# Prompt attention begun inside the norms before it, and softmax maxima and sums copied wide by GpSimd for two full-width products a block

## The chip, the cores and the metric

The kernel runs on one NeuronCore of one Trainium2 chip. The time is the device time of one execution in microseconds (us), measured from outside the profile; lower is better. A profiled execution gives, beside its time, a span (first to last recorded instruction) and a record of every instruction. The engines are named as the profile names them: PE is TensorE (PEld its weight loads), DVE is VectorE, ACT is ScalarE, POOL is GpSimd, SP is SyncE, which here only issues DMAs.

## The reference, cut to what matters

Two layers of a decoder are computed for 1024 prompt rows and 64 sample rows (8 sequences of 8), all in float32: RWKV-7 mixing and a gated ConvFFN, then dilated sliding-window attention and a second ConvFFN. The change touches the seam between the first ConvFFN and the attention, and the attention of the prompt rows.

```python
        x = x + rmsnorm(mo, g[1])
        hn = rmsnorm(x, g[2])
        fo, cs = conv_ffn(hn, ...)
        x = x + rmsnorm(fo, g[3])        # end of layer 0
    ...
        hn = rmsnorm(x, g[0])            # layer 1 begins
        mo, kvs = dilated_attention(hn, pos, bufs, at_wqkv[ib], at_wo[ib])

def dilated_attention(xn, pos, bufs, wqkv, wo):
    qkv = (xn @ wqkv).reshape(b, t, 3, N_GROUPS, ATT_HEADS, ATT_HEAD_DIM)
    for gi in range(N_GROUPS):           # (window, dilation) = (128,1), (512,4), (2048,16)
        q = rope(qkv[:, :, 0, gi], pos)
        k = rope(qkv[:, :, 1, gi], pos)
        v = qkv[:, :, 2, gi]
        o, lse = dilated_group_prompt(q, k, v, window, dil)   # banded softmax attention
        ...
    wts = jax.nn.softmax(jnp.stack(lses), axis=0)             # the three groups merged
    o = jnp.sum(wts[..., None] * jnp.stack(outs), axis=0)
```

## The kernel before, in words

Activations lie channel-major: 1088 rows (tokens) along the free axis, channels on the 128 partitions. The program is a series of blocks, each with one hand-written instruction list per engine and semaphores between them; between two blocks all engines meet. The order on each engine is the order in which its code calls the operations.

**The first ConvFFN's end (`tail`, layer 0).** The down projection runs in 8 units of 7 sub-products (a Strassen-like scheme, `seventh`, L430) and the two norms after it (that of the ConvFFN's output and the first of layer 1) run over four row blocks of 272, called 0 to 3. Blocks 0 and 1 lie beside the down projection; blocks 2 and 3 are left for the end. There ACT squares (L588), PE sums the squares over channels with a matrix of ones (`late_statistic`, L404, 8 matmuls a block), ACT takes the root (L567), DVE inverts it (L798) and scales the rows into `m.H` (`block_normed`, L826).

**Prompt attention (`prompt_attention`).** 12 slots, one for each pair of heads and group (4 pairs, 3 groups). Each slot has a preparation and 8 attention blocks of 128 queries. The preparation makes q and k by 7 sub-products for each half of the rows (P1 to P7, `part`, L2566, 4 matmuls each of 272 columns), v by a plain product over three row blocks (V0, V1, V2, `product`, L2545), rotates q and k (`rotate`, L2576 on PE; `turned`, L2763 to L2778 on DVE) and transposes v (L2587, for group 2 L2589). P6 and P7 need sums of weight quarters (POOL, L2524 to L2529) and, for all slots once, sums of row blocks of `m.H` (DVE, `sums_of_tokens`, L2738 to L2743). The preparation of slot s+1 is woven into the ten iterations of slot s (`advance`, by the table `STEPS`); that of slot 0 stands alone ahead of the loop.

**One attention block.** `scores` (L2618, contraction over 64 partitions, the two heads on two row halves of PE), bias and negated maximum on DVE (L2796, L2800), exp with its sum on ACT (L2701), transposes of the weights (`turn`, L2630), a copy by ACT (L2711), then `values`: products of v and the weights (L2645, L2648), each head on 64 of PE's 128 columns, and four more products (L2652) that spread the block's maxima `nm` and sums `zz` (one number for a query and head) over 64 channels each: the stationary operand is one column repeated 64 times, the moving operand the identity. DVE copies the result out (L2808). `values(n)` comes two iterations after `scores(n)`. In the first slot of head pairs 1 to 3 DVE also merges the three groups of the pair before (`merge`).

## Time and profile before

| | us |
|---|---|
| median of 3 runs | 4000.13 (4000.05 to 4004.37) |
| the profiled execution, its own time | 4001.5 |
| its span | 3999.7 |
| first norms' end (last L404 matmul to the attention's first) | 2124.2 to 2135.39 |
| scores of slot 0's first block | 2185.30 |
| scores of slot 11's first block | 2896.00 |

PE is busy for 92% of the span. Times in rows are from the start of the span. A matmul of this kernel shows as two records of PE; `x8` in a row is eight records, so four matmuls. The granted clock of PE (PEclk) is a share of 2.4 GHz: 1.00 is 2.4, 0.5 is 1.2. A row's busy time on PE runs to the modelled end of its last matmul; the distance from a row's start to the next row's start is what the group took.

### The profile page before, as it was taken

How to read it: one execution, taken by the hardware profiler on the slowest of the kernel's cores; microseconds unless marked ns; L12 is line 12 of the kernel's file. 1: busy time of each engine (PE TensorE's matmuls, PEld its weight loads, DVE VectorE, ACT ScalarE, POOL GpSimd, SP SyncE). 2: the span in 40 equal slices, each digit the busy share in tenths (PEclk: the TensorE clock that was granted, in tenths of full speed). 3: DMA queues.
4: the chain of work that ended last, by engine and by line, in shares of the span. 5: the costliest groups of instructions: out<-in, count | busy, mean ns of one | idle time of the engine just before them, and what ended most of it. 6: DMA issues, size and time to landing. Idle time of an engine off the chain costs nothing. (4 is left out here: it accounts for less than half of the span.)

```text
span 3999.7 us, 80774 instructions
## 1 busy us (share of the span) xinstructions
PE 3677.7 (92%) x35376; PEld 2856.0 (71%) x35376; DVE 2264.1 (57%) x3406; ACT 819.9 (20%) x1870; POOL 740.1 (19%) x504
## 2 busy tenths in 40 slices
PE   7999688888799999999997999999967999999997
PEld 4888466666656888877785777777644688887886
DVE  8441577676447566672636446565555666667253
ACT  6110334433222011110111222222223110111000
POOL 1221000000012222213432101010102222221343
PEclk9999899999999999999998999999988999999999
DMA  2221211100121111112322111111383111112232
GB/s 81 85 76 69 66 36 41 35 29 29 44 93 51 44 44 44 44 45 95 113 70 80 39 46 39 46 41 46 125 297 138 46 44 38 40 44 74 87 104 79
DMA packets 119046, 268.80 MB, mean 67 GB/s; under 512 B 38056, under 2 KB 59944, under 8 KB 116264
## 3 DMA queue, kind: packets, MB, share of 16 engines
q1 hardware_dynamic: 118696, 263.63, 19.0%
q8 instruction: 281, 4.60, 0.5%
q14 instruction: 69, 0.57, 0.0%
HBM read 214.64 MB, written 48.95 MB: 66 GB/s over the span
## 5 line engine op out<-in xcount | busy, mean ns | idle before, releaser
L373 PE MATMUL ps<-sb_h,sb_w 128*128 128x272 f32 x1672 | 408.1, 392 | 1.4 <-ACT sb_tmp L522 1.4
L373 PEld LDWEIGHTS ps<-sb_h,sb_w 128*128 128x128 f32 x1672 | 317.5, 190 | 67.6 <-issue 2.3
L373 PE MATMUL ps<-sb_x,sb_w 128*128 128x272 f32 x1216 | 291.1, 392 | 0.0
L373 PEld LDWEIGHTS ps<-sb_x,sb_w 128*128 128x128 f32 x1216 | 231.0, 190 | 47.6
L430 PE MATMUL ps<-sb_big,sb_w 128*128 128x272 f32 x1056 | 251.9, 397 | 2.5 <-issue 1.3
L430 PEld LDWEIGHTS ps<-sb_big,sb_w 128*128 128x128 f32 x1056 | 202.9, 192 | 46.8 <-issue 4.3
L725 DVE SCALAR_TENSOR_TENSOR sb_big<-sb_tmp,sb_big 128x1024 f32<-128x1024 f32 (+1 forms) x176 | 203.3, 1155 | 13.2
L2545 PE MATMUL ps<-sb_h,sb_w 128*128 128x384 f32 (+1 forms) x576 | 186.9, 468 | 0.0
L1409 PE MATMUL ps<-sb_x,sb_w 128*128 128x272 f32 x768 | 183.8, 392 | 0.0
L343 PE MATMUL ps<-sb_h,sb_w 128*128 128x384 f32 (+1 forms) x576 | 177.1, 469 | 3.9 <-DVE sb_tmp L700 2.1
L1409 PEld LDWEIGHTS ps<-sb_x,sb_w 128*128 128x128 f32 x768 | 145.9, 190 | 30.1
L430 PE MATMUL ps<-sb_x,sb_w 128*128 128x272 f32 x672 | 160.2, 394 | 0.0
L752 DVE TENSOR_TENSOR sb_big<-sb_big,ps 128x544 f32<-128x544 f32 x38 | 27.4, 722 | 233.4 <-PE ps L373 233.3
L343 PEld LDWEIGHTS ps<-sb_h,sb_w 128*128 128x128 f32 x576 | 109.1, 190 | 70.7 <-issue 5.6
L2755 DVE TENSOR_TENSOR sb_big<-sb_big,ps 128x272 f32<-128x272 f32 x120 | 52.6, 438 | 185.0 <-PE ps L2566 179.9
L2701 ACT ACTIVATE sb_w<-sb_w,sb_tmp 128x128 f32<-128x128 f32 (+1 forms) x192 | 84.9, 443 | 333.4 <-DVE sb_tmp L2800 333.4
L725 DVE SCALAR_TENSOR_TENSOR sb_w<-sb_tmp,sb_w 128x1024 f32<-128x1024 f32 (+1 forms) x176 | 143.3, 814 | 13.2
L430 PEld LDWEIGHTS ps<-sb_x,sb_w 128*128 128x128 f32 x672 | 128.5, 191 | 26.8
L373 PE MATMUL ps<-sb_x,sb_lanes 128*128 128x272 f32 x608 | 145.5, 392 | 0.0
L373 PE MATMUL ps<-sb_x,sb_tmp 128*128 128x272 f32 x608 | 145.5, 392 | 0.0
L2566 PE MATMUL ps<-sb_x,sb_w 128*128 128x272 f32 x576 | 145.0, 398 | 0.0
L2545 PEld LDWEIGHTS ps<-sb_h,sb_w 128*128 128x128 f32 x576 | 106.9, 190 | 53.1
(396 smaller groups left out, 7067.6 us busy)
## 6 DMA issues: line engine op xcount, KB each, us to landing
sb_w<-wup SPq DMA_DIRECT2D x88, 512.0 KB, 4.1
sb_w<-wdown SPq DMA_DIRECT2D x48, 704.0 KB, 4.1
sb_w<-wqkv SPq DMA_DIRECT2D x36, 512.0 KB, 3.5
sb_w<-wrkv SPq DMA_DIRECT2D x24, 512.0 KB, 5.5
sb_tmp<-wdown SPq DMA_DIRECT2D x16, 704.0 KB, 4.0
sb_x<-kT SPq DMA_DIRECT2D x10, 1024.0 KB, 12.0
rkv_scratch<-sb_big SPq DMA_DIRECT2D x18, 544.0 KB, 6.5
sb_big<-vc SPq DMA_DIRECT2D x9, 1024.0 KB, 11.6
```

The lines of the kernel that those rows point to most:

```text
L343: mm = pe.matmul(m.ps[:, 3 * q + b, 0:n], wt[f % 2][q][:, k, :], m.H[:, k, t0:t0 + n], start=(k == 0), stop=(k == KT - 1))
L373: mm = pe.matmul(m.ps[:, 2 * HOME[f][p] + e, 0:PIECE], w, rhs[:, k, e * PIECE:(e + 1) * PIECE], start=(k == 0 and p not in ("P2", "P3")), ...
L430: mm = pe.matmul(m.ps[:, BANK[n, p], 0:PIECE], lhs[:, k, :], rhs(k), start=(k == 0 and p not in ("P2", "P3")), stop=(k == HF - 1), skip_gr ...
L725: ins = dve.scalar_tensor_tensor(out=out, in0=tap(j), scalar=cw(j), in1=out, op0=ALU.mult, op1=ALU.add)
L752: dve.tensor_tensor(U2, U2, pair_ps(f, "P6"), ALU.add).then_inc(parted, 1)
L1409: mm = pe.matmul(m.ps[:, bank, 0:PIECE], lhs[:, k, :], rhs(k), start=(k == 0 and p not in ("P2", "P3")), stop=(k == 3), skip_group_check=True)
L2545: mm = pe.matmul(m.ps[:, ring(s, p), 0:w], wt[t][:, k, :], m.H[:, k, t0:t0 + w], start=(k == 0), stop=(k == KT - 1))
L2566: mm = pe.matmul(m.ps[:, ring(s, p), 0:PIECE], lhs[:, k, :], rhs[:, k, :], start=(k == 0 and n not in ("P2", "P3")), stop=(k == 3), skip_g ...
L2701: ins = act.activation(SM[n % 2][:, h, lo:2 * P], SM[n % 2][:, h, lo:2 * P], ACT.Exp, bias=nm[:, n, h:h + 1], accum_out=zz[:, n, h:h + 1])
L2755: dve.tensor_tensor(out, kept, ps, op).then_inc(ptd, 1)
```

## The change

**Slot 0 begun in the norms.** A class `FirstSlot` owns the semaphores of the slot's weights and places for them in other buffers (`m.tmp`, part of `m.w`). In `tail` of layer 0, SP loads the slot's q, k and v weights once the last sub-product of the down projection is done, instead of at the attention block's start. PE runs 3 of P1's 4 matmuls and 3 of V0's 8 between the statistics of norm blocks 2 and 3, four more of V0 behind the statistics of block 3, and seven of V1's 8 once `m.H` has row block 2. The last matmul of each stands in the attention block, where it signals. A table `AT_FIRST` takes the place of `STEPS` for slot 0: V0, P1, V1, P2 and V2 first, then P6 and the rest.

**Maxima and sums by full width.** `nm` and `zz` lie side by side (`nmzz`, 4 numbers a block). For each block POOL multiplies them, each repeated 64 times, by ones into a buffer of 128 x 256 (`widen`, two buffers in turn), and PE takes its halves as 128-wide stationary operands of two products, where it had four of 64. PE waits for the copy (`widened`), POOL for the exp of the block and for the products of the block two before. POOL's weight sums of slot s+2 stand between the copies of blocks 6 and 7 of slot s; before, they followed one another without copies between.

The third edit keeps two semaphores of the mixer's weights alive over both calls of `tail`, so that the second call waits for higher values of them.

```diff
@@ tail, sync @@
+            if ahead is not None:
+                sp.wait_ge(product, down(NDOWN - 1, "P3"))
+                ahead.load(sp)
             keep_block(2)
             keep_block(3)
@@ tail, tensor @@
             if two_norms:
-                for b in (2, 3):
-                    for k in range(KT):
-                        late_statistic(b, k)
+                for k in range(KT):
+                    late_statistic(2, k)
+                pe.wait_ge(parted, PARTS + 5 * NDOWN)
+                pe.wait_ge(padded, len(pads) + 2 * NDOWN)
+                pe.wait_ge(ahead.loaded[0], 16)
+                pe.wait_ge(applied, spread_at(1, 1))
+                ahead.first_part(pe, range(3))
+                pe.wait_ge(ahead.loaded[2], 32)
+                ahead.value_product(pe, 0, range(3))
+                for k in range(KT):
+                    late_statistic(3, k)
+                ahead.value_product(pe, 0, range(3, KT - 1))
+                pe.wait_ge(applied, spread_at(1, 2))
+                ahead.value_product(pe, 1, range(KT - 1))
@@ class FirstSlot @@
+    def load(self, sp):
+        for q in range(2):
+            sp.dma_start(self.pair[q], self.a["wqkv"][12 * q]).then_inc(self.loaded[q], 16)
+        for r in range(2):
+            sp.dma_start(self.value[r], self.a["wqkv"][24][:, 4 * r:4 * r + 4, :]).then_inc(self.loaded[2], 16)
@@ prompt_attention @@
+    AT_FIRST = [([("V", 0), ("P1", 0), ("V", 1)], [("P2", 0), ("V", 2)]),
+                ([("P6", 0)], [("P7", 0), ("P5", 0)]),
...
@@ prompt_attention, gpsimd @@
-            for s in range(NSLOT):
+            def weight_sums(s):
                 if s:
                     wait_piece(pool, s - 1, ("P3", 1))
+                A = quarters(s)
...
+            def widen(s, n):
+                pool.wait_ge(expd, 8 * s + n + 1)
+                if 8 * s + n >= 2:
+                    pool.wait_ge(nfull, 8 * s + n - 1)
+                pool.tensor_tensor(wide[:, n % 2, :].rearrange("p (q e) -> p q e", q=4), nmzz[:, n, :].unsqueeze(2).broadcast_to([P, 4, 64]),
+                                   m.ones[:, 0:64].unsqueeze(1).broadcast_to([P, 4, 64]), ALU.mult).then_inc(widened, 1)
+
+            weight_sums(0)
+            weight_sums(1)
+            for s in range(NSLOT):
+                for n in range(8):
+                    widen(s, n)
+                    if n == 6 and s + 2 < NSLOT:
+                        weight_sums(s + 2)
@@ prompt_attention, tensor, values @@
-                for q, t in ((1, nm), (2, zz)):
-                    for h in range(2):
-                        mm = pe.matmul(ps[64 * h:64 * h + 64, q * P:(q + 1) * P],
-                                       t[:, n, h:h + 1].broadcast_to([P, 64]), m.ident[:, :], start=True, stop=True)
+                pe.wait_ge(widened, 8 * s + n + 1)
+                for q in range(2):
+                    mm = pe.matmul(ps[:, (q + 1) * P:(q + 2) * P], wide[:, n % 2, q * P:(q + 1) * P], m.ident[:, :], start=True, stop=True)
                 mm.then_inc(nfull, 1)
```

How the instructions stand on PE at the seam, first before (L404 is a late statistic, L2566 a sub-product of q and k, L2576 a rotation, L2545 a product of v, L2618 the first scores):

```order
L404 MATMUL ps<-sb_x,sb_ones 128x272 x16
L120 UNCONDITIONAL_BRANCH
L2535 UNCONDITIONAL_BRANCH
L2566 MATMUL ps<-sb_h,sb_w 128x272 x4
L2566 MATMUL ps<-sb_x,sb_lanes 128x272 x4
...
L2576 MATMUL ps<-sb_big,sb_tmp 128x272 x2
L2545 MATMUL ps<-sb_h,sb_w 128x384 x8
L2576 MATMUL ps<-sb_big,sb_tmp 128x272 x2
L2545 MATMUL ps<-sb_h,sb_w 128x384 x8
L2576 MATMUL ps<-sb_big,sb_tmp 128x272 x3
L2545 MATMUL ps<-sb_h,sb_w 128x320 x8
```

and after (L407 is the late statistic, L2298 P1, L2307 the products of v, L2650 the other sub-products):

```order
L407 MATMUL ps<-sb_x,sb_ones 128x272 x8
L2298 MATMUL ps<-sb_h,sb_tmp 128x272 x3
L2307 MATMUL ps<-sb_h,sb_tmp 128x384 x3
L407 MATMUL ps<-sb_x,sb_ones 128x272 x8
...
L120 UNCONDITIONAL_BRANCH
L2612 UNCONDITIONAL_BRANCH
L2307 MATMUL ps<-sb_h,sb_w 128x384
L2298 MATMUL ps<-sb_h,sb_tmp 128x272
L2307 MATMUL ps<-sb_h,sb_w 128x384
L2650 MATMUL ps<-sb_h,sb_tmp 128x272 x4
```

Seventeen matmuls are now ahead of the branch that ends the block, all v products ahead of P6, and none between the rotations: these follow one another.

One block's end on PE after the change (L2732 the values on half columns, L2736 the new products, L2702 the next scores on half rows):

```order
L2732 MATMUL ps<-sb_w,sb_tmp 64x128 x2
L2736 MATMUL ps<-sb_ident,sb_big 128x128 x2
L2702 MATMUL ps<-sb_big 128x128 x4
```

Before, between the same neighbours stood four of 64 columns, `L2652 MATMUL ps<-sb_ident,sb_tmp 64x128 x4`. On POOL, after the change (L2586 to L2591 are the weight sums, L2597 a copy):

```order
L2597 TENSOR_TENSOR sb_big<-sb_tmp,sb_ones 128x256 x7
L2586 TENSOR_TENSOR sb_w<-sb_w 128x512
L2587 TENSOR_TENSOR sb_w<-sb_w 128x512
L2589 TENSOR_TENSOR sb_lanes<-sb_w 128x512
L2591 TENSOR_TENSOR sb_tmp<-sb_w,sb_lanes 128x512
L2597 TENSOR_TENSOR sb_big<-sb_tmp,sb_ones 128x256 x8
```

Before, POOL had only the four sums a slot; now 96 copies lie between them.

## Rows read from the trace of the kernel before

**Rows 1.** Busy time by stretch: us from:to, length, engines (instructions), PEclk, DMA share, GB/s.
```profile
2117.80:2124.30 6.50, 6.38 (x16) 4.46 (x16) 6.28 (x12) 2.82 (x9) 0.13 (x1) 0.61 0.48 171
...
2135.40:2141.30 5.90, 3.96 (x8) 2.46 (x8) 5.83 (x4) 0.40 (x1) 5.76 (x3) 0.62 0.66 254
...
2185.30:2896.00 710.70, 700.89 (x4146) 516.51 (x4145) 390.73 (x604) 179.17 (x549) 60.92 (x42) 0.99 0.15 55
```
**Rows 2.** Timeline of PE at the seam: start, busy us, engine, line [idle before <-releaser].
```profile
2113.13 0.72 PE L404 MATMUL ps<-sb_x,sb_ones 128*128 128x272 f32 x2 [0.20 <-ACT sb_x L588]
...
2117.84 6.38 PE L404 MATMUL ps<-sb_x,sb_ones 128*128 128x272 f32 x16 [3.98 <-ACT sb_x L588]
2135.39 3.96 PE L2566 MATMUL ps<-sb_h,sb_w 128*128 128x272 f32 x8 [11.18 <-DMA sb_w<-wqkv]
2141.35 2.10 PE L2566 MATMUL ps<-sb_x,sb_lanes 128*128 128x272 f32 x8 [2.00 <-POOL sb_lanes L2527]
```
**Rows 3.** Timeline of DVE and POOL at the seam.
```profile
2126.70 3.39 DVE L826 SCALAR_TENSOR_TENSOR sb_h<-sb_x,sb_gains,sb_big 128x272 f32<-128x272 f32 x8
...
2130.41 1.29 DVE L2738 TENSOR_TENSOR sb_x<-sb_h 128x1088 f32<-128x1088 f32 x1 [0.32 <-PEq L120]
...
2135.55 2.35 DVE L2738 TENSOR_TENSOR sb_x<-sb_h 128x1088 f32<-128x1088 f32 x1
...
2139.17 2.13 POOL L2527 TENSOR_TENSOR sb_lanes<-sb_w 128x512 f32<-128x512 f32 x1
...
2142.52 2.20 DVE L2743 TENSOR_TENSOR sb_x<-sb_x,sb_h 128x1088 f32<-128x1088 f32 x1
```
**Rows 4.** Timeline, all engines: the end of slot 0's preparation.
```profile
2166.67 5.32 PE L2545 MATMUL ps<-sb_h,sb_w 128*128 128x384 f32 x16
...
2170.58 1.26 POOL L2524 TENSOR_TENSOR sb_w<-sb_w 128x512 f32<-128x512 f32 x1 [27.01 <-DMA sb_w<-wqkv]
...
2171.83 1.08 PE L2576 MATMUL ps<-sb_big,sb_tmp 128*128 128x272 f32 x4
...
2173.73 1.63 DVE L2778 TENSOR_TENSOR sb_big<-sb_big 128x544 f32<-128x544 f32 x1
...
2180.53 0.79 DVE L2763 TENSOR_TENSOR sb_big<-ps,sb_big 128x272 f32<-128x272 f32 x2
...
2182.02 0.73 DVE L2778 TENSOR_TENSOR sb_big<-sb_big 128x544 f32<-128x544 f32 x1
```
**Rows 5.** Timeline of PE: blocks' values, then transposes of v or scores (slot 2).
```profile
2371.41 0.61 PE L2652 MATMUL ps<-sb_ident,sb_tmp 128*64 128x128 f32 x8
2371.95 1.09 PE L2587 MATMUL ps<-sb_ident,sb_big 128*128 128x128 f32 x8
2373.03 0.44 PE L2648 MATMUL ps<-sb_w,sb_tmp 128*64 128x128 f32 x4
2373.27 0.64 PE L2652 MATMUL ps<-sb_ident,sb_tmp 128*64 128x128 f32 x8
2373.83 0.49 PE L2618 MATMUL ps<-sb_big 64*128 64x128 f32 x4
```
**Rows 6.** Timeline of PE in slot 1, iteration 8: two full-width transposes, then v.
```profile
2307.35 0.60 PE L2630 MATMUL ps<-sb_ident,sb_w 128*128 128x128 f32 x4
2307.78 2.32 PE L2545 MATMUL ps<-sb_h,sb_w 128*128 128x320 f32 x8
```
**Rows 7.** Groups by line, PE, whole span: busy us, mean ns of one record.
```profile
L2652 PE MATMUL ps<-sb_ident,sb_tmp 128*64 128x128 f32 x768 | 60.3, 278 | 0.0
```
**Rows 8.** Timeline of PE: the end of slot 3, where DVE merges.
```profile
2439.40 0.44 PE L2645 MATMUL ps<-sb_w,sb_tmp 128*64 128x128 f32 x4 [3.07 <-DVE sb_tmp L2808]
```
**Rows 9.** Busy time by stretch, columns as in rows 1: slot 4's first iteration.
```profile
2440.50:2446.30 5.80, 5.80 (x22) 4.29 (x20) 1.48 (x4) 2.36 (x7) 0.00 (x0) 0.73 0.50 197
```
**Rows 10.** POOL's L961, one line: duration of one, ns min/median/max.
```profile
L961 POOL TENSOR_TENSOR sb_x<-sb_big,sb_w x24: 748/952/966, 2104.7 to 3992.5; 128x272 f32<-128x272 f32 x24
```
**Rows 11.** Timeline of SP's DMA issues at the attention's end.
```profile
2904.82 18.78 SPq L2329 DMA_DIRECT2D sb_h<-c_smask  x12
```

More of the change, by code:

```diff
@@ L57, in tiles, with tail @@
     return region[:, start:start + count * width].rearrange("p (n w) -> p n w", w=width)
-def tail(m, a, layer, src, kt, weights, mixed, middle, reload=None, save=None, early=None):
+def tail(m, a, layer, src, kt, weights, mixed, middle, mixer_in, reload=None, save=None, early=False, ahead=None):
     nc = m.nc
@@ L121, in tail @@
         sem = lambda n: ctx.enter_context(nc.semaphore(f"t{layer}_{n}"))
-        wo_first, wo_rest = early if early is not None else (sem("wo_first"), sem("wo_rest"))
+        wo_first, wo_rest = mixer_in
         xin = sem("xin") if reload is not None else None
@@ L215, in _ @@
         def _(sp):
-            if early is None:
+            if not early:
                 sp.dma_start(wot[:, 0], weights[0]).then_inc(wo_first, 16)
@@ L2366, in merge, with prompt_attention @@
             dve.tensor_tensor(self.AO[:, i, 0:SEQ], N[0], Z[1], ALU.mult)
-def prompt_attention(m, a, scratch, later):
+def prompt_attention(m, a, scratch, later, slot):
     nc = m.nc
@@ L2388, in prompt_attention @@
              ("rQ", 2): ("P2", 1), ("rQ", 3): ("P3", 1), ("rK", 2): ("P4", 1), ("rK", 3): ("P5", 1)}
-    PIECES = [(s, p) for s in range(NSLOT) for step in ENDS for p in step]
+    PIECES = [(s, p) for s in range(NSLOT) for step in (ENDS if s else FIRST_ENDS) for p in step]
     NUMBER = {p: n for n, p in enumerate(PIECES)}
@@ L2402, in prompt_attention @@
         last_in[bank] = (s, (n, u))
+    assert all(BANK[0, p] == bank for p, bank in slot.BANKS.items())
     TAKEN, counts = {}, {"a": 0, "d": 0}
@@ L2413, in prompt_attention @@
             sem(n) for n in ("scores", "biased", "maxed", "exp", "pt_psum", "pt", "out_psum", "out"))
-        sums_done, token_sums = sem("sums"), sem("token_sums")
-        wl = [sem(f"wl{n}") for n in range(3)]
+        sums_done, token_sums, widened = sem("sums"), sem("token_sums"), sem("widened")
+        wl = slot.loaded
         bt = lambda n: m.big[:, n * T:(n + 1) * T]
@@ L2426, in prompt_attention @@
         S2, S3, S4 = tiles(m.lanes, 0, 4, P), tiles(m.w, 3 * D + 2048, 4, P), tiles(m.tmp, o + 1568, 4, P)
-        A = [[wt[q][:, 4 * r:4 * r + 4, :] for r in range(2)] for q in range(2)]
+        quarters = lambda s: [[(wt if s else slot.pair)[q][:, 4 * r:4 * r + 4, :] for r in range(2)] for q in range(2)]
         TS = [tiles(m.x, j * 4 * HALF, 4, HALF) for j in range(4)]
@@ L2474, in weights @@
                 sp.dma_start(wt[t], a["wqkv"][t * 12 + g * 4 + i]).then_inc(wl[t], 16)
-            for t in range(3):
-                weights(0, t)
             for t, n in ((rot, "c_rot"), (SIN, "c_sin"), (COS, "c_cos"), (masks, "c_amask")):
@@ L2595, in advance @@
                     return
-                for p in STEPS[n][turn]:
+                for p in (STEPS if s else AT_FIRST)[n][turn]:
                     if p[0] == "V":
@@ L2810, in _ @@
             sums_of_tokens()
[L2811 removed]
+            for step in FIRST_ENDS:
                 for p in step:
```

71 lines of the change are left out of this document (54 added, 17 removed).

## The prediction, as put on record before the run

> **What bounds the kernel now.** I read the busy time by stretch first. Over the attention loop, from slot 0's first scores to slot 11's, PE is busy for 700.9 of 710.7 us [rows 1]: the reader is to see that whatever is added to PE's list there is added to the time, unless it falls where PE waits for something else. Then the timeline of PE at the seam between ConvFFN and attention. Here PE is not busy: it stands idle for 3.98 us before the statistics of norm block 3, for 11.18 us before the attention's first matmul, which the weights' DMA releases, and for 2.00 us before P6 [rows 2]. It also runs slowly: the granted clock is 0.61 and 0.62 in the two busy stretches, so mostly at 1.2 GHz [rows 1]. The timeline of DVE and POOL shows what goes on meanwhile: the last scaling into `m.H`, then DVE's sums of row blocks (1.29 us each alone, 2.2 to 2.35 while POOL makes the weight sums) [rows 3].
>
> So the change has a part where PE has room (the seam), and a part where it has none (two products a block in place of four).
>
> **Part one: slot 0 in the norms.** I follow PE along the new list.
>
> Between the statistics of norm blocks 2 and 3 PE is free from about 2113.8 to 2117.84 [rows 2]. A v matmul of 384 columns takes 5.16 / 8 = 0.65 us (2166.67 to 2171.83), and a matmul of 272 columns 0.46: from P6 to the first v product there are 13 sub-products of 4 and 3 rotations, 55 matmuls in 2166.67 - 2141.35 = 25.3 us [rows 2, 4]. Three of each make 3.3 us. They fit, if the clock is full, and PE is then not idle before the statistics of block 3, which took 6.38 us for 8 at clock 0.61 [rows 1, 2] and would take 8 x 0.46 = 3.7. DVE must scale block 2 (3.39 us, as for block 3 [rows 3]) before it can use them, so I count 0.6 us, between 0 and 2.7. The 4 + 7 v matmuls behind them (7.1 us) lie beside DVE's inversion and scaling; they end about when the last scaling does. The blocks change at 2129.8 where it was 2130.4 [rows 3].
>
> Then the last matmuls of V0, P1 and V1, P2 and V2 (8 of 320 columns, 8 x 0.54): 1.76 + 1.84 + 4.3 = 7.9 us, to 2137.7. The weights' wait is gone, since the weights are asked for at the down projection's end, ahead of all of this. What is late next is DVE: P6 needs four sums of row blocks, and POOL now makes its weight sums beside them from the start. The same pair of lists took 2135.55 to 2144.72, 9.2 us for four [rows 3]; so P6 starts at about 2139.1. POOL's third sum, which P6 also needs, takes 6 us from the weights' landing (2135.39 to 2141.35 [rows 2, 3]) and is ready before. Gained at P6: 2.3 us, and the 14.7 us of v products and P2's 1.8 are behind it.
>
> From P6 on, 12 sub-products and a rotation: 49 matmuls, 22.5 us, to 2161.6. Here the cover goes. Before, the rotations stood between the v products, and DVE's work on them (a pair: 2180.53 to 2182.75, 2.2 us [rows 4]) was hidden. Now seven rotations follow each other: the last sub-product's take and one rotation 2.6 us, three pairs 6.7 us, and some 2 us for POOL's sums of slot 1, whose weights are asked for at 2161.6 and which start some 5 us later (before, at 2170.58 [rows 4], with the last sub-product done two rotations before 2166.67); an addition of DVE took 1.63 us under them and 0.73 without [rows 4]. That makes 11.3 us, of which PE works 4. Slot 0's scores start at about 2173, before at 2185.3 [rows 1]: 12.3 us gained. After that rest of 7 us PE starts at the lower clock: after the 3.07 us of rest at slot 3's end [rows 8] the next 5.8 us had clock 0.73, which is 1.6 us lost [rows 9]. Here I take 2.5 us, 1.6 to 4. Part one: -9.8 us, between -13 (no clock loss, DVE undisturbed) and -5 (half clock also in the norms, so that the extra matmuls push statistic 3 back by 3 us).
>
> **Part two: two full-width products for four of half width.** In a list by line this looks like a gain: L2652 is busy for 60.3 us [rows 7], and its matmuls are halved in number. The timeline says otherwise. Eight records of L2652 start at 2371.41, and the next group at 2371.95: 0.54 us. Four records of L2648, half width too, take 0.24 [rows 5]. Two heads' halves run at the same time, one on each half of the columns. Two full-width matmuls of 128 columns take 0.43 us [rows 6], the same as four halves without the 0.10 us that leaving the half-width form costs. So nothing is saved, and a change of form is added. A full-width group between half-width ones took 1.08 us for eight records [rows 5], 0.86 of them at 0.43 for four: 0.22 for filling and leaving. The new products cost 0.10 (leaving half width) + 0.43 + 0.16 to 0.22, that is 0.69 to 0.75, where 0.54 stood: 0.15 to 0.21 more, wherever the scores (half rows) follow, six of eight blocks a slot. I take 0.16 x 66 = 10.6 us for slots 0 to 10. Where a full-width group followed (18 blocks) nothing changes; where half-width transposes followed (4), 0.3 each, 1.2 us.
>
> The Trainium skill ("TensorEngine Tiling (Array Packing)", Key Properties) says that a change of tiling mode drains the engine; the rows' 0.10 us at each change agree, and nothing here rests on it. Its Instruction Overhead section gives each matmul about 60 cycles; by that, 192 matmuls fewer would be an estimated 4.8 us saved at 2.4 GHz, and the sum would be 5 us lower. The rows show no such time between the halves.
>
> Against it stand the ends of slots 3, 6 and 9: there PE waits 3 us for DVE [rows 8], so some 0.9 us of each slot's extra lie in that wait: -2.7. But DVE is without rest there, and POOL's copies read the same memory. A copy is 256 columns: 0.75 to 0.97 us by the nearest row, of 272 [rows 10]; eight a slot, and the weight sums come about 6 us later, beside the merge's last additions. I take +1 us for each of the three slots, 0 to 3. The waits of PE for a copy I cost at nothing: it may start when the block before last is done, two iterations of some 6.5 us (710.7 / 110) ahead of its use, and even behind POOL's four weight sums (5 to 8.5 us) the copy of block 7 is there some 5 us early. Behind PE's wait would be queued the whole next iteration. The last slot's extra, and POOL's memsets, which now come behind its copies, are hidden behind SP's 18.78 us of mask issues that end the block [rows 11]. The third edit costs nothing: the second tail waits for the same DMAs by higher counts. Part two: 10.6 + 1.2 - 2.7 + 3 = +12 us, between +4 and +18.
>
> **Sum.** 4001.5 - 9.8 + 12 = 4003.7 us in terms of the profiled execution, which lay 1.4 us above the median of the runs; for the median 4002.
>
> **The rivals.** What a measurement of this kernel can tell from no change is about 0.2%, 8 us.
>
> *A, faster: the seam's gain without the loop's cost.* If the 0.15 us a block lie where PE would wait anyway, or the form's change costs once and not twice, part two is +2, and with part one at -12 the time is 3990. For it: PE has 9.8 us of rest in the loop. Against: three rests of 3 us are most of it [rows 8], and the gap behind L2652 is there whatever follows [rows 5]. A variant: the two products cost half of L2652's 0.63 us a block, -30 us and 3962; against it speaks that halves run in pairs.
>
> *B, slower: POOL slows DVE where it has no rest.* In slots 3, 6 and 9 DVE works through the merge. If each copy costs it 0.95 us, and the later weight sums 3 us more, PE's wait at the end grows by up to 8 us instead of 1, with a longer stretch at the lower clock; 3 slots make about +15 and the time 4017. It decides from the point where DVE is still busy when PE wants the result copied: that point is already passed by 3.07 us [rows 8]. Against it: the copies overlap in part with DVE's reads from PSUM and its reciprocals.
>
> *C, the norms don't have the room.* At half clock the six matmuls take 6.6 us instead of 3.3 and push the statistics of block 3, and with them everything, by some 3 us; part one is -6 to -7, the time 4005. Statistic 2's last matmul took 0.72 us with its tail [rows 2], against 0.80 a matmul in the slow stretch, so the clock was full just before, and I think this less likely.
>
> **Chances.** The forecast 0.48 and C 0.10, both within 0.2% of the time before (3992 to 4008). A: 0.20, in both its variants. B, or part two at its upper end: 0.22. Faster by over 0.2% 0.20, within 0.58, slower 0.22. The range that leaves one in ten on each side: 3990 to 4013.
>
> **What would show it.** Scores of slot 0 at about 2173; no DMA wait before the attention's first matmul; a rest of PE between the last sub-product and those scores, and a clock under 1.00 after them. In the loop: slots 0 to 10 longer by about 1 us each, with gaps on both sides of the new products; from slot 0's to slot 11's scores 723 us for 710.7. Wrong it would be if these slots are no longer than before, if PE waits for POOL's copies (a releaser POOL at the new products), or if P6 starts before 2138.

## The result, and the profile after

The changed kernel took 4012.89 us (median of 17 runs, 4006.70 to 4022.95) where the kernel before took 4004.37 (17 runs beside it, 3993.95 to 4015.53): ratio 1.0019, interval 1.0012 to 1.0026, so 5 to 10 us slower. The forecast was 4002 us with a range of 3990 to 4013, and the most likely of its three classes was "within 0.2%". The median lies at the upper edge of the range, and the ratio at the edge of that class. Both parts of the change did in the main what the prediction's mechanisms say; the balance between them came out some 5 us worse.

One run of the same program differs from the next before the change even begins: the first late statistic of norm block 2 starts at 2106.05 us in the profiled run before, at 2106.72 after, and between 2098.73 and 2112.94 in the experiments below, whose instructions up to there are the same. So traces are compared by stretch, each from an event to an event, and whole kernels by the medians of their runs.

Busy time by stretch after the change (us from:to, length, then PE, PEld, DVE, ACT, POOL busy with instructions, granted clock, DMA share, GB/s). The stretches are: first late statistic to slot 0's first scores, from there to slot 11's, on to the sampled attention's first matmul, and the sampled attention:

```profile
2106.72:2174.13 67.41, 56.78 (x217) 40.02 (x217) 53.00 (x70) 12.05 (x27) 24.43 (x19) 0.96 0.25 87
2174.13:2901.42 727.29, 716.92 (x3792) 522.91 (x3793) 389.01 (x604) 177.81 (x546) 117.29 (x128) 0.99 0.15 53
2901.42:2931.73 30.31, 24.70 (x114) 15.53 (x114) 13.56 (x25) 10.37 (x42) 8.91 (x11) 0.56 0.55 166
2931.73:3020.85 89.12, 64.25 (x1220) 45.82 (x1220) 44.90 (x69) 19.93 (x38) 0.37 (x1) 0.82 0.83 309
```

The same of the kernel before, without the loop, which is in [rows 1]:

```profile
2106.05:2185.30 79.25, 60.29 (x217) 42.93 (x217) 51.28 (x70) 10.05 (x25) 22.93 (x19) 0.85 0.22 80
...
2896.00:2925.18 29.18, 16.21 (x146) 10.12 (x145) 13.13 (x25) 10.36 (x42) 0.43 (x2) 0.82 0.57 174
2925.18:3011.31 86.13, 57.23 (x1219) 40.86 (x1220) 44.90 (x69) 19.99 (x38) 0.37 (x1) 0.90 0.86 320
```

The lengths give the ledger: ahead of the seam +0.67, seam -11.84, loop +16.59, last slot +1.13, sampled attention +2.99, the rest of the program (988.40 us before, 986.48 after) -1.9. Together +7.6, the difference of the two spans (4007.3 and 3999.7).

**The seam after.** The timeline of PE answers to [rows 2] and [rows 4] (start, busy us, engine, line, and in brackets the idle time before and its releaser):

```profile
2114.36 1.54 PE L2298 MATMUL ps<-sb_h,sb_tmp 128*128 128x272 f32 x6
...
2119.43 3.48 PE L407 MATMUL ps<-sb_x,sb_ones 128*128 128x272 f32 x14 [0.20 <-ACT sb_x L602]
...
2130.39 0.88 PE L2307 MATMUL ps<-sb_h,sb_w 128*128 128x384 f32 x2 [0.38 <-PEq L120]
...
2138.60 2.07 PE L2650 MATMUL ps<-sb_x,sb_lanes 128*128 128x272 f32 x8
...
2161.64 2.46 PE L2660 MATMUL ps<-sb_big,sb_tmp 128*128 128x272 f32 x10
2164.83 1.16 PE L2660 MATMUL ps<-sb_big,sb_tmp 128*128 128x272 f32 x4 [0.74 <-DVE sb_big L2846]
2167.13 1.06 PE L2671 MATMUL ps<-sb_ident,sb_big 128*128 128x128 f32 x8 [1.14 <-DVE sb_big L2846]
2174.13 0.80 PE L2702 MATMUL ps<-sb_big 64*128 64x128 f32 x4 [5.93 <-DVE sb_big L2861]
```

The reader is to see three things. The statistics of block 3 (L407) take 0.72 and 3.48 us where they took 6.38 at clock 0.61. The waits of 11.18 us for the DMA and of 2.00 us for POOL are gone: the v products go on over the block change, and P6 follows at 2138.60 without a gap. And a new rest stands at the end, 7.8 us in three pieces, all released by DVE's rotations. The DVE timeline of that rest:

```profile
2162.66 0.71 DVE L2851 TENSOR_TENSOR sb_big<-sb_big 128x544 f32<-128x544 f32 x1
...
2167.24 1.72 DVE L2851 TENSOR_TENSOR sb_big<-sb_big 128x544 f32<-128x544 f32 x1
...
2172.45 1.63 DVE L2861 TENSOR_TENSOR sb_big<-sb_big 128x544 f32<-128x544 f32 x1
```

From 2167.11 us POOL makes slot 1's weight sums beside it, and three of DVE's four additions take 1.63 to 1.72 us in place of 0.71 (the fourth, which began 0.3 us before one of POOL's sums ended, 0.91).

**The first iteration of slot 0.** Its stretch, from the first scores to the next, of before and then of after:

```profile
2185.30:2189.59 4.29, 4.29 (x22) 3.26 (x22) 0.84 (x2) 3.19 (x8) 0.00 (x0) 1.00 1.01 373
```

```profile
2174.13:2180.29 6.16, 6.16 (x21) 4.55 (x21) 0.84 (x2) 1.28 (x5) 0.61 (x1) 0.68 0.45 166
```

PE is busy throughout in both; 1.87 us more, at a mean clock of 0.68. For its first 4 us the clock was 0.51, which is the lower of the two levels, 1.2 GHz.

**The loop.** Two later iterations of slot 0, the same blocks in both kernels, before and then after. The third number is PE's busy time, equal to the length:

```profile
2196.15:2201.90 5.75, 5.75 (x41) 4.50 (x41) 2.69 (x5) 1.61 (x5) 0.00 (x0) 1.00 0.00 0
2201.90:2209.71 7.81, 7.81 (x55) 6.25 (x53) 2.37 (x4) 2.29 (x7) 0.00 (x0) 1.00 0.01 2
```

```profile
2186.85:2192.81 5.96, 5.96 (x38) 4.59 (x37) 2.69 (x5) 1.61 (x5) 0.00 (x0) 1.00 0.00 0
2192.81:2200.82 8.01, 8.01 (x49) 6.33 (x49) 2.37 (x4) 2.29 (x7) 0.61 (x1) 1.00 0.01 2
```

Fewer matmuls, the same clock, and 0.21 and 0.20 us more. Of slot 0's eight stretches from one block's scores to the next one's, one is the 1.87 us above, one (6.56 us) does not change, and the other six are each 0.20 to 0.22 longer. The last of them (17.45 us before, 17.67 after) holds the ends of three blocks. Behind two of these stands full-width work, and there the new products take 0.01 us more: they come 0.10 us later behind the values, and the work behind them is done 0.10 us sooner. One block's end in slot 2 shows where this is (PE's timeline, answering to [rows 5]; L2732 the values on half columns, L2736 the new products, L2702 the next scores on half rows):

```profile
2323.06 0.44 PE L2732 MATMUL ps<-sb_w,sb_tmp 128*64 128x128 f32 x4
2323.43 0.71 PE L2736 MATMUL ps<-sb_ident,sb_big 128*128 128x128 f32 x4
2324.07 0.68 PE L2702 MATMUL ps<-sb_big 64*128 64x128 f32 x4
```

The first start to the last is 1.01 us. How long the slots are, by the starts of their first scores (us):

| | slot 0 | 1 | 2, 5, 8 (each) | 3 | 4 | 6 | 7 | 9 | 10 |
|---|---|---|---|---|---|---|---|---|---|
| before | 63.10 | 65.47 | 59.96 | 66.71 | 66.63 | 67.83 | 66.70 | 67.49 | 66.91 |
| after | 66.22 | 67.00 | 61.39 | 67.90 | 68.70 | 68.25 | 68.54 | 67.91 | 68.61 |

**What PE waits for in the loop.** The list of waits (line, releaser: us in total, times, longest), of before and of after:

```profile
PE ps L2645 <- DVE sb_tmp L2808: 6.1, 2, 3.1
PE ps L2645 <- DVE sb_big L2808: 3.4, 1, 3.4
```

```profile
PE ps L2729 <- DVE sb_tmp L2891: 6.3, 2, 3.1
...
PE ps L2729 <- DVE sb_big L2891: 3.5, 1, 3.5
```

These are the three rests at the ends of slots 3, 6 and 9, 9.5 us before and 9.8 after. No wait for POOL is among them.

### The profile page after: what moved, and what is told of

Its sections match the earlier page's. It is cut to its first block and busy times, and to the rows that moved or that the text cites. A ratio compares the mean times of both kernels' runs of the same rounds, so it can differ in the third digit from the quotient of the medians.

```text
span 4007.3 us, 80196 instructions
## 1 busy us (share of the span) xinstructions
PE 3697.0 (92%) x34992; PEld 2864.4 (71%) x34992; DVE 2264.6 (57%) x3406; ACT 820.6 (20%) x1870; POOL 806.9 (20%) x600
## 5 line engine op out<-in xcount | busy, mean ns | idle before, releaser
L376 PEld LDWEIGHTS ps<-sb_h,sb_w 128*128 128x128 f32 x1672 | 317.5, 190 | 67.7 <-issue 2.3
L376 PE MATMUL ps<-sb_x,sb_w 128*128 128x272 f32 x1216 | 291.1, 392 | 0.0
L433 PE MATMUL ps<-sb_big,sb_w 128*128 128x272 f32 x1056 | 251.4, 396 | 2.5 <-issue 1.3
L2597 POOL TENSOR_TENSOR sb_big<-sb_tmp,sb_ones 128x256 f32<-128x256 f32 x96 | 66.0, 688 | 625.8 <-PE ps L2736 445.1
L1423 PE MATMUL ps<-sb_x,sb_w 128*128 128x272 f32 x768 | 183.8, 392 | 0.0
L346 PE MATMUL ps<-sb_h,sb_w 128*128 128x384 f32 (+1 forms) x576 | 177.1, 469 | 3.9 <-DVE sb_tmp L714 2.1
L2625 PE MATMUL ps<-sb_h,sb_w 128*128 128x384 f32 (+1 forms) x528 | 171.8, 468 | 0.0
L433 PE MATMUL ps<-sb_x,sb_w 128*128 128x272 f32 x672 | 160.1, 394 | 0.0
L346 PEld LDWEIGHTS ps<-sb_h,sb_w 128*128 128x128 f32 x576 | 109.1, 190 | 70.6 <-issue 5.6
L1423 PE MATMUL ps<-sb_big,sb_w 128*128 128x272 f32 x576 | 142.0, 396 | 3.1 <-DVE sb_big L1301 2.6
```

What stands on the lines that cost most here:

```text
L346: mm = pe.matmul(m.ps[:, 3 * q + b, 0:n], wt[f % 2][q][:, k, :], m.H[:, k, t0:t0 + n], start=(k == 0), stop=(k == KT - 1))
L376: mm = pe.matmul(m.ps[:, 2 * HOME[f][p] + e, 0:PIECE], w, rhs[:, k, e * PIECE:(e + 1) * PIECE], start=(k == 0 and p not in ("P2", "P3")), ...
L433: mm = pe.matmul(m.ps[:, BANK[n, p], 0:PIECE], lhs[:, k, :], rhs(k), start=(k == 0 and p not in ("P2", "P3")), stop=(k == HF - 1), skip_gr ...
L1423: mm = pe.matmul(m.ps[:, bank, 0:PIECE], lhs[:, k, :], rhs(k), start=(k == 0 and p not in ("P2", "P3")), stop=(k == 3), skip_group_check=True)
L2597: pool.tensor_tensor(wide[:, n % 2, :].rearrange("p (q e) -> p q e", q=4), nmzz[:, n, :].unsqueeze(2).broadcast_to([P, 4, 64]), m.ones[:, ...
L2625: mm = pe.matmul(m.ps[:, ring(s, p), 0:w], wt[2][:, k, :], m.H[:, k, t0:t0 + w], start=(k == 0), stop=(k == KT - 1))
```

## The experiments

The open question was which of the two halves of part two costs the time. The **form theory** is the prediction's: PE pays for a change of form around each pair of full-width products, and the copies cost nothing. The **copies theory** is rival B's mechanism: POOL's 96 copies, and the weight sums that come later, slow DVE or are waited for. For the seam the theories were that its gain comes from the work that fills PE's rests, or from the weights' wait alone. The kernel before ran beside each group: 4004.35 us (22 runs) beside the first four kernels, 4005.53 (17 runs) beside the last four.

**seam_only**: the changed kernel without part two.

```diff
-                pe.wait_ge(widened, 8 * s + n + 1)
-                for q in range(2):
-                    mm = pe.matmul(ps[:, (q + 1) * P:(q + 2) * P], wide[:, n % 2, q * P:(q + 1) * P], m.ident[:, :], start=True, stop=True)
+                for q, t in ((1, nm), (2, zz)):
+                    for h in range(2):
+                        mm = pe.matmul(ps[64 * h:64 * h + 64, q * P:(q + 1) * P],
+                                       t[:, n, h:h + 1].broadcast_to([P, 64]), m.ident[:, :], start=True, stop=True)
```

(and POOL without `widen`.)

> Slot 0 begun in the norms as in the changed kernel, but the maxima and sums spread by four half-width products straight from nm and zz, and no copies on POOL. Theory 1 (the seam gains 11 us, the change of form on PE costs 15 us in the loop): slot 0's scores at about 2174 as in the changed kernel, from there to slot 11's scores 712 us (710.7 before plus 1.6 for the lower clock at the start), span about 3990, time 0.25% below the kernel before. Theory 2 (copies on POOL slow DVE, not PE's form): the same here, since both causes are gone; the run measures the seam alone. Theory 3 (the seam's gain is given back by the clock and by later waits): the loop is over 718 and the time within 0.1% of before.

Measured: 3990.13 us (11 runs), ratio 0.9970, interval 0.9958 to 0.9981: 8 to 17 us faster than before. Stretches of the seam and the loop:

```profile
2098.73:2165.67 66.94, 58.05 (x216) 40.62 (x217) 52.54 (x70) 12.05 (x27) 24.44 (x19) 0.92 0.25 87
2165.67:2879.80 714.13, 704.35 (x4145) 518.82 (x4145) 390.40 (x604) 177.40 (x546) 60.98 (x42) 0.98 0.15 54
```

The seam is 12.3 us shorter than before, and the loop 3.4 longer; of this 2.9 us lie in slot 0's first iteration, 7.18 us for 4.29 at a mean clock of 0.58. Slots 2, 5 and 8 take 59.96 us each, as before. One block's end in its slot 2:

```profile
2312.82 0.44 PE L2720 MATMUL ps<-sb_w,sb_tmp 128*64 128x128 f32 x4
2313.09 0.61 PE L2724 MATMUL ps<-sb_ident,sb_tmp 128*64 128x128 f32 x8
2313.63 0.68 PE L2690 MATMUL ps<-sb_big 64*128 64x128 f32 x4
```

The first start to the last is 0.81 us, against 1.01 with the new products. So part one alone is a gain of some 12 us, and everything that the whole change lost lies in part two. The expectation had 1.6 us for the lower clock at slot 0's start, and it took 2.9.

**wide_only**: the kernel before with part two alone (the inverse edit, with `widen` and the order of the weight sums as in the diff of the change).

> The kernel before with the copies and the two full-width products alone, slot 0 where it was. Theories 1 and 2: scores of slot 0 at 2185.3, the loop 725 to 726 us, span about 4015, time 0.35 to 0.4% above the kernel before. Theory 3: loop 711 to 716, time within 0.15%.

Measured: 4022.18 us (5 runs), ratio 1.0047, interval 1.0035 to 1.0060: 14 to 24 us slower.

```profile
2105.38:2187.28 81.90, 62.96 (x217) 44.73 (x217) 51.39 (x70) 10.05 (x25) 23.16 (x19) 0.81 0.22 78
2187.28:2913.77 726.49, 716.11 (x3794) 522.40 (x3793) 388.59 (x604) 179.73 (x549) 117.41 (x128) 0.99 0.15 54
```

The loop is 15.8 us longer with nothing changed at the seam; slots 2, 5 and 8 take 61.39 us, exactly as in the changed kernel. The seam's instructions are those of before, and it took 2.6 us more at a clock of 0.81 for 0.85; why is open. Part two costs the time, by either theory so far. Of the 19 us by the ratio the loop is 15.8; the last slot (30.23 us) and the sampled attention (89.39) are longer here by 1.1 and 3.3 us, as they are in the changed kernel.

**narrow_from_copies**: the changed kernel, POOL's copies and waits kept, but four half-width products from the copies.

```diff
-                    mm = pe.matmul(ps[:, (q + 1) * P:(q + 2) * P], wide[:, n % 2, q * P:(q + 1) * P], m.ident[:, :], start=True, stop=True)
+                    for h in range(2):
+                        mm = pe.matmul(ps[64 * h:64 * h + 64, (q + 1) * P:(q + 2) * P], wide[:, n % 2, q * P + 64 * h:q * P + 64 * h + 64],
+                                       m.ident[:, :], start=True, stop=True)
```

> The changed kernel with POOL's copies and PE's wait for them kept, but the maxima and sums spread by four half-width products that read the copies. Theory 1: the loop 712 to 714 us, span about 3991, as in the run with the seam alone. Theory 2 (copies on POOL and their contention): the loop 725 to 727. The difference between this run and the seam alone is the cost of the copies themselves; I expect under 2 us.

Measured: 3991.29 us (6 runs), ratio 0.9966, interval 0.9953 to 0.9979.

```profile
2170.96:2883.74 712.78, 702.15 (x4145) 517.22 (x4145) 387.88 (x604) 177.63 (x546) 122.28 (x128) 0.99 0.15 54
```

POOL is busy for 122.28 us with all the copies in it, and the loop takes 712.78 us against 714.13 without them; slots 2, 5 and 8 again 59.96. The copies theory falls: whatever the copies do to DVE doesn't reach PE's path. What the copies and the later weight sums can have cost is the 0.8 us by which PE is idle longer in this loop (712.78 - 702.15 = 10.6 us, in seam_only 714.13 - 704.35 = 9.8).

**wide_of_ones**: the other half alone, the full-width products without copies. It leaves out the spreading of maxima and sums: the stationary operand is the buffer of ones.

```diff
-                pe.wait_ge(widened, 8 * s + n + 1)
                 for q in range(2):
-                    mm = pe.matmul(ps[:, (q + 1) * P:(q + 2) * P], wide[:, n % 2, q * P:(q + 1) * P], m.ident[:, :], start=True, stop=True)
+                    mm = pe.matmul(ps[:, (q + 1) * P:(q + 2) * P], m.ones[:, :], m.ident[:, :], start=True, stop=True)
```

> The seam with two full-width products a block whose stationary operand is the constant matrix of ones: no copies on POOL and no wait for them. This leaves out the spreading of maxima and sums, the outputs of attention are not the reference's. Theory 1 (form of the products): the loop 727 us as in the changed kernel (714.1 with half-width products). Theory 2 (copies): 714.

Measured: one run, 4020.02 us.

```profile
2180.31:2909.11 728.80, 718.87 (x3792) 524.22 (x3792) 389.70 (x604) 177.31 (x546) 60.43 (x42) 0.99 0.15 53
```

With POOL at 60.43 us, as before the change, the loop has its whole extra (728.80; 727.29 with the copies), and slots 2, 5 and 8 their 61.39. The stretches of the two runs settle it, though this one's total is a single run: the time goes to the form of the products on PE, and not to where their operand comes from.

**wide_first**: the changed kernel with the two full-width products ahead of the block's values instead of behind them. The same instructions, in an order in which the scores (half rows) follow the values (half columns) and the full-width products stand behind other full-width work in most blocks.

```diff
+                pe.wait_ge(widened, 8 * s + n + 1)
+                for q in range(2):
+                    pe.matmul(ps[:, (q + 1) * P:(q + 2) * P], wide[:, n % 2, q * P:(q + 1) * P], m.ident[:, :], start=True, stop=True)
                 b4 = before(g, n)
...
-                pe.wait_ge(widened, 8 * s + n + 1)
-                for q in range(2):
-                    mm = pe.matmul(ps[:, (q + 1) * P:(q + 2) * P], wide[:, n % 2, q * P:(q + 1) * P], m.ident[:, :], start=True, stop=True)
```

> The changed kernel with one order turned: in each block the two full-width products stand ahead of the values products on half columns, so behind full-width work, where they add no change of form; copies on POOL and the number of matmuls as in the changed kernel. Theory 1: the loop falls from 727.3 to about 712 to 714, span about 3992. Theory 2 (copies): the loop stays at 725 to 727, span 4005 to 4007.

Measured: 3996.89 us (11 runs), ratio 0.9982, interval 0.9974 to 0.9991: 15 us under the changed kernel by the ratios.

```profile
2170.98:2887.59 716.61, 706.17 (x3793) 531.61 (x3793) 387.46 (x604) 177.69 (x546) 122.15 (x128) 0.99 0.15 54
```

```profile
2325.07 0.61 PE L2728 MATMUL ps<-sb_ident,sb_big 128*128 128x128 f32 x4
2325.61 0.44 PE L2735 MATMUL ps<-sb_w,sb_tmp 128*64 128x128 f32 x4
2325.98 0.69 PE L2702 MATMUL ps<-sb_big 64*128 64x128 f32 x4
```

The block's end takes 0.91 us, of which the products are 0.54: what the four halves took. Slots 2, 5 and 8 take 60.14 us, 0.18 more than with halves and 1.25 less than after the change. So it is not the full width that costs but its place between two half-width groups of different kind. In forms: after the change a block goes full, half columns, full, half rows; here full, half columns, half rows, as with the four halves. It is no faster than seam_only: the two products take the halves' 0.54 us.

**early_load**: the kernel before with the early loads, but none of the matmuls in the norms (V0, P1 and V1 stand whole in the attention block, in the order of `AT_FIRST`).

```diff
+            if ahead is not None:
+                sp.wait_ge(product, down(NDOWN - 1, "P3"))
+                ahead.load(sp)
```

> The seam's early weight loads and new order, products of half width, but none of slot 0's matmuls ahead of the change of blocks: all 17 stand behind it. If the gain comes from filling PE's rest in the norms: from the first late statistic to slot 0's scores 77 to 78 us (66.9 with the matmuls in the norms, 79.25 before), P6 starting about 20 us behind the block change. If it comes from the weights' wait of 5 us that is gone: 74.

Measured: 4008.39 us (10 runs), ratio 1.0005, interval 0.9993 to 1.0017: no difference.

```profile
2108.82:2188.97 80.15, 61.28 (x216) 43.27 (x216) 52.59 (x70) 12.08 (x27) 24.43 (x19) 0.88 0.21 73
```

PE's timeline at its seam:

```profile
2120.71 6.29 PE L407 MATMUL ps<-sb_x,sb_ones 128*128 128x272 f32 x16 [4.07 <-ACT sb_x L594]
2133.19 5.46 PE L2299 MATMUL ps<-sb_h,sb_tmp 128*128 128x384 f32 x8 [6.19 <-PEq L120]
...
2154.53 2.00 PE L2632 MATMUL ps<-sb_x,sb_lanes 128*128 128x272 f32 x8
```

The weights' wait has gone, and PE starts its first product at the block change (2133.19) instead of 5 us behind it. Yet V0, P1, V1, P2 and V2, 32 matmuls, now stand ahead of P6, which starts at 2154.53 (2141.35 before), and no longer cover DVE's rotations behind it; and the statistics of block 3 take 6.29 us, for 6.38 before. The expectation had 77 to 78 us for this seam, and it took 80.15. With this order of the list, an 11 us wait taken away was worth nothing by itself: the gain of part one is the work moved into the rests. The early loads with the order of before were not run.

**turns_early**: seam_only with rotations of `AT_FIRST` moved ahead, between the sub-products. The edit also puts one `drain` on DVE, ahead of q's third rotation.

```diff
-                ([("P1", 1)], [("P6", 1), ("P2", 1)]),
-                ([("P7", 1), ("rQ", 0)], [("P5", 1)]),
-                ([("P4", 1)], [("P3", 1), ("rQ", 1)]),
-                ([("rK", 0)], [("rK", 1)]),
+                ([("P1", 1), ("rQ", 0)], [("P6", 1), ("P2", 1)]),
+                ([("P7", 1), ("rQ", 1)], [("P5", 1), ("rK", 0)]),
+                ([("P4", 1), ("rK", 1)], [("P3", 1)]),
+                ([], []),
@@ take, vector @@
+                if s == 0 and p == ("rQ", 2):
+                    dve.drain()
```

> The seam alone (slot 0 begun in the norms, products of half width, no copies), with four of slot 0's eight rotations put back among the sub-products of the second half of the rows, where DVE has room, so that only four follow the last sub-product. If DVE's chain of seven rotations is what holds slot 0's scores back and cools PE: from the first late statistic to slot 0's scores 61 us where the seam alone has 66.9, slot 0 63 to 64 us where it has 66.0, and the time 0.15 to 0.2% below the seam alone. If the weights of slot 1 or POOL's sums hold it back instead: 65 to 67 and slot 0 as long as before.

Measured: 3986.04 us (6 runs), ratio 0.9952, interval 0.9936 to 0.9969: 12 to 26 us faster than before, and the fastest kernel of this study.

```profile
2103.04:2166.12 63.08, 56.71 (x216) 40.15 (x216) 51.02 (x70) 12.05 (x27) 20.28 (x17) 0.97 0.26 93
```

```profile
2166.12 0.49 PE L2690 MATMUL ps<-sb_big 64*128 64x128 f32 x4 [3.39 <-DVE sb_big L2852]
```

The seam is 3.9 us shorter than in seam_only and the last rest 3.39 us for 5.46: with four rotations behind the last sub-product in place of seven, DVE is less far behind at the end. The expectation had 61 us for the seam and 63 to 64 for slot 0, which took 64.79; so the way was right and the size about two thirds. The loop took 713.26 us. Against seam_only's median the 4.1 us are about what the seam says, though the two intervals overlap.

**late_sums**: seam_only, with POOL's sums of slot 1 behind DVE's rotations.

```diff
+                if s == 1:
+                    pool.wait_ge(roped, 2)
                 weight_sums(s)
```

> The seam alone, with POOL's weight sums of slot 1 held back until slot 0's q and k are rotated. If these sums slow DVE's rotations by reading the same memory: from the first late statistic to slot 0's scores 64 to 64.5 us for 66.9, and slot 0 up to 1 us longer, since its P6 then waits for the sums. If not: 66.9.

Measured: one run, 3994.11 us.

```profile
2108.00:2172.40 64.40, 58.06 (x216) 40.64 (x216) 50.02 (x70) 12.06 (x27) 18.35 (x15) 0.93 0.26 91
```

The seam is 2.5 us shorter than seam_only's: that is what POOL's sums cost DVE at the end of the preparation (DVE's busy time there is also 2.5 us less, 50.02 for 52.54), and the prediction's estimate for it was 2 us. Slot 0 didn't grow: 65.61 us for 66.00. (The single run's total carries an upstream of 2108.00 us against 2098.73, so it can't be compared.)

## Why the prediction was right or wrong

**The norms have the room: right.** Six matmuls stand between the statistics of blocks 2 and 3, and the second group starts at 2118.51 for 2117.84, the 0.67 us by which everything was already later. Rival C is out. The 2.0 us that its statistics gain at full clock (from the first start to the end of the last 4.40 us for 6.38) don't reach the end of the block, since DVE's scaling sets it: the change of block is at 2130.39 for 2130.41, a gain of 0.7 us once that offset is taken out, as the prediction had it.

**P6 at about 2139.1, released by DVE: the time right, the releaser not.** P6 started at 2138.60 right behind the last of V2, and DVE's sums were done just ahead of it, at 2138.50. They took 1.29, 2.20, 2.35 and 2.20 us, 8.1 from 2130.39, not the 9.2 taken from before: DVE's first started 0.05 us ahead of POOL's first (2130.39 and 2130.44) and took what it takes alone, while POOL's took 2.37 us for the 1.27 it takes alone. Before, POOL's had started first, and DVE's took 2.35. Without the 0.67 us by which everything was late, P6 stands at 2137.9, so the prediction's own sign of being wrong, a start before 2138, is not met by the time of the trace, and by a hair with that offset taken out.

**The rotations' end: right.** Last sub-product's end at 2161.6 (2161.6 forecast; here two errors met, P6 0.5 us earlier and the 49 matmuls behind it 23.0 us for 22.5), scores at 2174.13 (2173 forecast), with 7.8 us of rest between (7 forecast), and late_sums shows the 2 us of it that are POOL's as 2.5. The seam gained 11.84 us where -12.3 stood.

**The clock after that rest: right.** 2.5 us were taken, between 1.6 and 4. Slot 0's first iteration was longer by 1.87 us in the changed kernel; in the other runs with the early loads it was longer by 2.89 (seam_only), 2.32 (early_load, 6.61 us) and 1.68 (turns_early, 5.97 us), at a mean clock of 0.58, 0.63 and 0.71. Part one in the changed kernel: -11.8 + 1.9 = -9.9 by the stretches, for -9.8. The 723 us that the prediction named for the loop left this clock out, which its sum has: with it, 725 was forecast and 727.29 measured.

**The form's price: the right step, mis-sized.** The prediction had 0.16 us a block, range 0.15 to 0.21, for the six blocks of eight with scores behind them, nothing where full-width work follows, and 0.3 where half-width transposes follow. The three kinds are as it said, and so is the 0.3. But with scores behind them it was 0.20 to 0.21 (1.01 - 0.81 in slot 2, 5.96 - 5.75 and 8.01 - 7.81 in slot 0), which makes some 13.5 us of 66 blocks for 10.6. The working of 0.16 took the gap on entering the full-width form from an upper bound less the halves' own tail. Shown is now: from the values' start the new products come 0.37 us later, where the halves came after 0.27 (the 0.10 of leaving half width), and the scores 0.64 us behind them, where they came 0.54 behind the halves.

There is a second, smaller part that the prediction hadn't: slots 2, 5 and 8 grew by 1.43 us each, 0.2 more than six times 0.20. There the last block's values stand 1.1 to 1.2 us behind the start of the transposes of v, and now PE waits 0.12 us for DVE to copy out the result of the block before. In all, the blocks' ends cost 15.3 us in eleven slots for a forecast of 11.8 (10.6 and 1.2), counted by the stretches of each slot without the first one of slots 0, 4, 7 and 10 and the last one of slots 6 and 9, where the clock differs (for these two, 0.17 us is taken, as in slot 3).

**The cover at the ends of slots 3, 6 and 9: wrong.** -2.7 us stood in the sum because PE rests there for 3 us. The rests are 9.8 us after and 9.5 before. A cover can hide only what PE does between the event that starts DVE's work and the end of that work. In slots 3 and 9 DVE works without a rest of over 0.25 us up to the copy that PE waits for, from 2418.92 us in slot 3 before (released by a rotation on PE) and from 2414.64 after; it takes 20.34 and 20.62 us. Between these two points PE has the ends of three blocks, and two of them are of the kind that costs 0.01. So at most 0.2 us of a slot's extra could be hidden, not 0.9, and DVE's own work grew by 0.3. What lengthens PE's blocks ahead of the start moves DVE with it.

Slots 6 and 9 did grow by only 0.42 us each, which looks like the cover, but the next ones, 7 and 10, grew by 1.84 and 1.70. The granted clock goes with that: before, 6.8 us at the lower level began inside slots 6 and 9, some 64.3 us into them; after, 3.4 us began behind their ends. In all 17.1 us of the loop were at the lower clock before, and 14.2 after, 4 of them in slot 0. By the stretches in which the clock differs, the last ones of slots 6 and 9 are 0.77 us shorter each than slot 3's 0.17 more would have made them, and the first ones of slots 4, 7 and 10 are 0.53, 0.30 and 0.16 longer: together -0.6 us, and that is what stands in the place of the -2.7. It was not forecast, and which instructions end up under the lower clock was luck.

**POOL's copies in DVE's way, +3: wrong for the time, but not for DVE.** A copy took 0.61 us where 0.75 to 0.97 was taken from a form with two tensor inputs of full size:

```profile
L2597 POOL TENSOR_TENSOR sb_big<-sb_tmp,sb_ones x96: 612/613/1007, 2176.8 to 2923.9; 128x256 f32<-128x256 f32 x96
```

(ns, shortest, median and longest.) DVE was busy 389.01 us in the loop for 390.73, PE never waited for a copy, and narrow_from_copies, which has them all, is as fast as seam_only. Yet the copies are not without effect. In slot 2 one of DVE's additions began 0.02 us behind a copy:

```profile
2344.18 0.61 POOL L2597 TENSOR_TENSOR sb_big<-sb_tmp,sb_ones 128x256 f32<-128x256 f32 x1 [5.56 <-PE ps L2736]
2344.20 1.17 DVE L2861 TENSOR_TENSOR sb_big<-sb_big 128x544 f32<-128x544 f32 x1
```

It ended 0.58 us after the copy and took 1.17 us for 0.73. In slot 0 a copy began 0.19 us behind such an addition (2214.31 and 2214.12): DVE's took its 0.73, and the copy 1.01. In the loop 19 of DVE's two-input operations were held by a copy in this way, 7.5 us in all by their lengths against those of the same operation alone, and the weight sums, which now come at other moments, held 9 of them for 5.8 us, where before they held 18 for 15.5. The two changes cancel in DVE's busy time, which is luck, and none of it reached PE. So rival B's mechanism exists, at up to 0.45 us a copy, but it did not set the time, though B's sign was the outcome. The two wrong terms, -2.7 and +3, nearly cancel in the forecast (+0.3), and -0.6 was found. Rival A is out too: part two was not +2 us.

**The last slot, hidden: not quite.** Its mask issues still end the block, and it grew by only 1.13 us. But from 2905.1 us the clock was at the lower level for 34 us; before the change the slot had mostly the upper one (mean 0.56 after, 0.82 before):

```profile
2916.23 1.22 PE L2736 MATMUL ps<-sb_ident,sb_big 128*128 128x128 f32 x4
```

```profile
2914.01 0.62 PE L2652 MATMUL ps<-sb_ident,sb_tmp 128*64 128x128 f32 x8
```

The new products take 1.22 us, where they took 0.71 in the loop, and the lower clock lasts into the sampled attention, which the prediction left out. PE's timeline of its first group of scores, up to the transposes of their softmax, before and after:

```profile
2929.04 0.42 PE L2881 MATMUL ps<-sb_x,sb_h 128*32 128x128 f32 x8 [1.12 <-DVE sb_h L2973]
...
2938.78 2.82 PE L2892 MATMUL ps<-sb_ident,sb_tmp 128*128 128x128 f32 x12 [5.00 <-ACT sb_tmp L2934]
```

```profile
2935.59 0.66 PE L2964 MATMUL ps<-sb_x,sb_h 128*32 128x128 f32 x8 [1.12 <-DVE sb_h L3056]
...
2947.09 2.82 PE L2975 MATMUL ps<-sb_ident,sb_tmp 128*128 128x128 f32 x12 [5.00 <-ACT sb_tmp L3017]
```

From the first start to the last are 9.74 us before and 11.50 after: 1.8 of the stage's 3.0 us, by the clock on PE's path. The ten kernels fall into two sets here. In four (before, seam_only, early_load, turns_early) at most 0.5 us of this stretch is at the lower clock, and it takes 9.74 us in each; in the other six 4.7 to 5.5 us are, and it takes 11.50 to 12.29. All four kernels with full-width products are among the six, but so are narrow_from_copies (12.29) and late_sums (12.14), so the form alone doesn't decide it. The other 1.2 us lie behind that stretch and are open: from there on the stage takes 72.1 to 72.5 us in the six kernels with halves, and 73.8, 74.0, 75.2 and 78.1 in the changed kernel, wide_only, wide_of_ones and wide_first.

**The sum.** Forecast +2.2 us, found +7.6 between the profiled executions. The 5.4 us between them are: seam with slot 0's clock -0.2, the form +3.5, cover and copies -0.9, the last slot +1.1, the sampled attention +3.0, ahead of the seam +0.7, behind it all -1.9 (the rest is rounding). So two terms failed, the form's price and a stage behind the changed one that was taken to stay the same; the first is shown by experiment, of the second only a part is traced. That the terms that failed in the other direction kept the error at 5 us is luck. And of the 11 us between the forecast 4002 and the median 4012.89, about 4 are not the change's: the kernel before had 4000.13 us in its first three runs, from which the forecast started, and 4004.37 in the 17 beside the changed kernel.

Beside the rows stands what the Trainium skill ("TensorEngine Tiling (Array Packing)", Key Properties) says of a drain at each change of tiling mode: the runs agree, and wide_first shows it most plainly, since the same matmuls with three changes of form a block instead of four are 10.7 us shorter in the loop (716.61 for 727.29). Its Instruction Overhead section, by which 192 matmuls fewer would have been an estimated 4.8 us gained, is not borne out: two full-width matmuls took the time of four halves.

## What to carry to other kernels

Count PE's time by starts, from one group's start to the next one's, never by a group's busy time: halves on two sides of the array run in pairs, and what a full-width group costs depends on its neighbours. Before cutting instructions, look at whether the cut puts a third form between two others; if it must be there, put it beside work of its own form. A rest at the end of a chain that passes through two engines in turn hides only what is added between the start of the other engine's unbroken work and the rest: find that start before counting on the cover. A wait for a DMA that is taken away was worth here only the work that was put in its place. And a change that alters PE's rests alters its clock, in the stages behind it too.

## What the runs showed of the hardware

- **A full-width group of two 128-column f32 matmuls between half-width ones costs 0.20 us more than the four halves**, at 2.4 GHz, in the six blocks of eight that have scores behind them, 0.30 with half-width transposes behind it and 0.01 with full-width work behind it; ahead of the values, beside full-width work, it costs 0.18 us in a slot's eight blocks.
- **POOL's multiply with two broadcast inputs was quicker than expected**, 0.61 us for 256 columns against 0.75 to 0.97 for 272 with plain ones.
- **DVE's additions and POOL's operations held each other up, the later one the longer**: an addition of DVE that began under one of POOL's operations ended some 0.58 us after it (1.17 us for 0.73 under a copy, 1.63 to 1.72 for 0.71 under three of four sums of 512 columns), and a copy that began under an addition of DVE took 1.00 us for 0.61.
- **The clock is a cost of its own**: a rest of 5.9 us ahead of slot 0's scores was followed by 4 us at 1.2 GHz, one of 5.46 us in seam_only by 6 us, and the lightly loaded last slot had a mean clock of 0.56 after the change and in wide_only, 0.82 before and 0.65 in seam_only.
